# Gate and value up projections of a decoder's ConvFFN as 2x2 block products with seven half products, in 20 of 22 chunks per layer

## The chip, the cores and the metric

The kernel runs on one core of one Trainium2 chip. The metric is the device time of one execution in microseconds, lower is better. Times of runs are medians; the profile is one execution of the same program.

## What is computed

A step of a two-layer decoder trunk on 1024 prompt tokens and 8 sample tokens together (N = 1032 columns, features on the partitions, D = 1024 = 8 chunks of 128). The change concerns only the ConvFFN that ends each layer, D_FF = 2816 = 22 chunks of 128:

```
def conv_ffn(h, buf, w_up, dw, dwb, w_down):
    u = h @ w_up
    full = jnp.concatenate([buf.astype(u.dtype), u], axis=1)
    gt, val = jnp.split(causal_dwconv(full, dw) + dwb, 2, axis=-1)
    return (jax.nn.silu(gt) * val) @ w_down, full[:, -(FFN_CONV_W - 1):]
```

h is the RMS-normed input, the convolution has three taps in time, and the result is added to the residual X. All is fp32.

## The kernel before

Every large product is made of fp32r matmuls in three terms: each operand is split into a high part and the rest, and high x high, low x high and high x low are summed in PSUM (`three`, L483). A weight tile of 128 x 1024 is loaded by SP into `wraw` (two slots), cast by POOL to `Wh` (L454) and subtracted by POOL to `Wl` (L456). An up tile (one chunk of gate or of value, all 1032 columns) is 8 input chunks x 3 terms x 3 column groups of 344 = 72 matmuls, into three PSUM banks; two sets of banks alternate.

The FFN of a layer is 11 sections of two chunks. A section is four up tiles (`up`: gate, value, gate, value) and then, on PE, the down product of the section before (`down`: 8 output chunks x 2 x 3 terms x 3 groups = 144 matmuls). DVE evacuates each up tile into `ub` with the norm's factor, adds the two earlier taps (`cb<-ub,fp,cb`, a long one of 1024 columns and a short one of 8 per tap), multiplies gate and value, subtracts for the low part, and adds the down results to X (`xadd`). ACT does the last tap (`cb<-ub`), the Silu and the cast of the product to `Gh`. The order of each engine is the order in which the code is written; semaphores join them. The names that matter below: on PE `ffn`, `up`, `down`; on POOL `split`; on ACT `pair`; on DVE `section`, `evacuate`, `xadd`.

Of the kernel before, what the change touches and what calls it, by code (L numbers as in the profile page):

```python
# [23 lines left out]
F32 = mybir.dt.float32  # L24
# [6 lines left out]
P = 128  # L31
# [46 lines left out]
C_ID, C_TRI, C_ONE, C_LIM, C_EPS = 0, P, 2 * P, 3 * P, 4 * P  # L78
# [7 lines left out]
T_W1, T_W2 = 118, 134  # L86
T_WQ1, T_FFN1 = 142, 158
NT = 224


def build(nc, x_in, mem_in, wts, memw, cons, rope, selc, par, stc, stf0, stf1, stret,
          cache_k, cache_v, cmk, cmv, ptab,
          y, o_sbk, o_sbv, o_retp, o_rets, o_cvp, o_cvs, o_ffn0, o_ffn1, o_st0, o_st1, o_mk, o_mv):
    with ExitStack() as ctx:
# [34 lines left out]
        Wh = keep("Wh", [P, 2, 1024], F32R)  # L129
        Wl = keep("Wl", [P, 2, 1024], F32R)  # L130
        con = keep("con", [P, NCON])
        prm = keep("prm", [P, NPAR])
# [5 lines left out]
        dn, _ = layout([("acc_d", [P, N]), ("gap", [P, 424]), ("rst_d", [P, N])], tail)  # L138
# [9 lines left out]
        n_at = [sum(3 if k in DEFERRED else 1 for k in range(nk)) for nk in range(7)]  # L148
        C, _ = place("C", [P, KC, N], F32, x_at)
# [26 lines left out]
        def rst_of(nk):  # L176
# [68 lines left out]
        def ss(name):  # L245
# [11 lines left out]
            "xs_pm": 2, "xs_soft": 6, "xs_oh": 1, "f_dn": 6 * SEC, "g_lo": FC, "g_hi": FC,  # L257
            "f_fp": SEC, "f_gm": FC, "f_c": 16 * SEC, "f_sl": 3 * FC, "f_ft": 4 * SEC, "f_tl": SEC, "ld_stf": 16,
# [28 lines left out]
        F_W1 = F_FF0 + 6 * SEC  # L287
# [21 lines left out]
        def _(sp):  # L309
# [122 lines left out]
            ffn(1, T_FFN1, NT)  # L432
# [12 lines left out]
        def _(pool):  # L445
# [1839 lines left out]
```

## Time and profile before

| what | value |
|---|---|
| time, median of 3 runs (lowest, highest) | 3323.87 us (3321.55, 3325.44) |
| span of the profiled execution, first to last instruction | 3320.3 us |
| matmuls | 19166, PE busy 3187.2 us |
| DVE busy | 1901.6 us |
| ACT, POOL busy | 770.3, 778.4 us |
| granted TensorE clock, mean | 0.984 |

The profiled execution has no time of its own beside its span; the span lies 3.6 us under the median of the runs. Busy shares are averages over stages with other limits, so the FFN is read by its own stretches. A duration in the trace runs from an instruction's start to its end and includes what it waits for inside the engine; for matmuls, which overlap, the distance of starts is the price of one.

### The profile page before, as it was taken

The page shows a single profiled execution, that of the slowest core. Times are in us where ns is not written, and L with a number is a line of the kernel's source. Part 1 is how long each engine was busy: PE and PEld are TensorE (multiplying, and loading weights), DVE is VectorE, ACT ScalarE, POOL GpSimd, SP SyncE. Part 2 cuts the span into 40 slices and gives each one's busy share as a digit, 9 for nine tenths or more (in the row PEclk, how much of TensorE's full clock was granted, in tenths as well). Part 3 has the DMA queues.
Part 4 walks back from the last instruction along what each step waited for, and adds up shares of the span by engine and source line. Part 5 has one row for each costly group of instructions (what it writes and reads, how often), then busy time and mean ns, then how long its engine had stood idle before and what let it go on. Part 6 is the DMA issues. An engine that isn't in the chain of part 4 may idle for free.

```text
span 3320.3 us, 45267 instructions
## 1 busy us (share of the span) xinstructions
PE 3187.2 (96%) x19166; PEld 2955.8 (89%) x19166; DVE 1901.6 (57%) x2858; ACT 770.3 (23%) x1117; POOL 778.4 (23%) x424
## 2 busy tenths in 40 slices
PE   7999997799999999999999999799999999999998
PEld 7888887799589999999998877699579999999997
DVE  6655777552446555554557999652445645555457
ACT  4775222310222111111113222410122211111112
POOL 2112211132023333333332000132013333333331
PEclk9999998899999999999999999999999999999999
DMA  3111445324401111111112110123601111111112
GB/s 136 42 55 45 147 154 182 107 70 158 197 26 49 45 45 52 45 45 45 52 45 58 32 38 14 40 70 117 244 13 54 47 45 46 51 45 45 45 51 71
DMA packets 85756, 238.17 MB, mean 72 GB/s; under 512 B 15786, under 2 KB 23850, under 8 KB 83762
## 3 DMA queue, kind: packets, MB, share of 16 engines
q1 hardware_dynamic: 78226, 222.19, 20.1%
q10 hardware_dynamic: 7328, 13.09, 1.1%
q8 instruction: 151, 2.47, 0.3%
q14 instruction: 51, 0.42, 0.0%
HBM read 217.93 MB, written 17.32 MB: 71 GB/s over the span
## 4 chain that ended last, share of the span: by engine, by line
PE 80%; DVE 15%; issue 2%; DMA 1%; ACT 1%; SPq 0%; DVEq 0%; ACTq 0%
PE ps L483 66%; DVE ca L1413 3%; PE ps L874 2%; PE ps L797 2%; PE ps L785 2%; PE ps L851 2%; DVE tls L1417 1%; DVE X L1409 1%; PE ps L584 1%; PE ps L614 1%; DVE t L1409 1%; DVE junk L1615 1%; DVE Gl L1409 1%; PE ps L995 1%; DVE rst L1714 1%
## 5 line engine op out<-in xcount | busy, mean ns | idle before, releaser
L483 PE MATMUL ps<-Hh,Wh 128*128 128x344 f32 x3552 | 776.3, 327 | 41.6 <-DVE Hl L1409 17.0
L454 POOL CAST Wh<-wraw 128x1024 fp32r<-128x1024 f32 x210 | 223.1, 1063 | 2483.9 <-PE ps L483 2132.4
L483 PE MATMUL ps<-Hl,Wh 128*128 128x344 f32 x3552 | 759.1, 322 | 0.0
L483 PE MATMUL ps<-Hh,Wl 128*128 128x344 f32 x3552 | 755.7, 321 | 0.0
L483 PEld LDWEIGHTS ps<-Hh,Wh 128*128 128x128 f32 x3552 | 601.8, 190 | 69.3 <-issue 34.0
L483 PEld LDWEIGHTS ps<-Hl,Wh 128*128 128x128 f32 x3552 | 605.3, 190 | 0.0
L483 PEld LDWEIGHTS ps<-Hh,Wl 128*128 128x128 f32 x3552 | 597.8, 189 | 0.0
L456 POOL TENSOR_TENSOR Wl<-wraw,Wh 128x1024 fp32r<-128x1024 f32 x210 | 555.2, 2644 | 16.8
L1409 DVE TENSOR_TENSOR X<-ps,X 128x1032 f32<-128x1032 f32 (+1 forms) x216 | 246.8, 1150 | 288.7 <-PE ps L483 285.8
L1409 DVE TENSOR_TENSOR ub<-ps,rst_d 128x1032 f32<-128x1032 f32 x88 | 108.5, 1233 | 419.3 <-PE ps L483 236.5
L1042 ACT ACTIVATE cb<-ub,fp 128x1032 f32<-128x1032 f32 x88 | 110.1, 1251 | 968.6 <-DVE ub L1409 968.6
L1413 DVE SCALAR_TENSOR_TENSOR cb<-ub,fp,cb 128x1024 f32<-128x1024 f32 x176 | 274.0, 1557 | 93.6 <-ACT cb L1042 93.6
L483 PE MATMUL ps<-Gh,Wh 128*128 128x344 f32 x1008 | 216.4, 323 | 6.1 <-DVE X L1409 6.1
L483 PE MATMUL ps<-Gh,Wl 128*128 128x344 f32 x1008 | 214.6, 321 | 0.0
L483 PE MATMUL ps<-Gl,Wh 128*128 128x344 f32 x1008 | 214.4, 321 | 0.0
L483 PEld LDWEIGHTS ps<-Gh,Wh 128*128 128x128 f32 x1008 | 169.0, 189 | 12.1 <-DVE X L1409 12.1
L483 PEld LDWEIGHTS ps<-Gl,Wh 128*128 128x128 f32 x1008 | 170.4, 188 | 0.0
L483 PEld LDWEIGHTS ps<-Gh,Wl 128*128 128x128 f32 x1008 | 169.5, 188 | 0.0
L483 PE MATMUL ps<-Hh_s,Wh 128*128 128x344 f32 x768 | 164.7, 323 | 0.0
L483 PE MATMUL ps<-Hl_s,Wh 128*128 128x344 f32 x768 | 162.8, 320 | 0.0
L483 PE MATMUL ps<-Hh_s,Wl 128*128 128x344 f32 x768 | 162.2, 319 | 0.0
L1413 DVE SCALAR_TENSOR_TENSOR ca<-uu,cpar,ca 128x512 f32<-128x512 f32 (+1 forms) x232 | 155.1, 752 | 0.0
(272 smaller groups left out, 3465.4 us busy)
## 6 DMA issues: line engine op xcount, KB each, us to landing
wraw<-in_wts SPq DMA_DIRECT2D x224, 512.0 KB, 3.5
cc<-in_cmk SPq DMA_DIRECT2D x16, 1024.0 KB, 9.9
cc<-in_cmv SPq DMA_DIRECT2D x16, 1024.0 KB, 9.6
pg<-in_ck SPq DMA_DIRECT2D x48, 256.0 KB, 2.8
pg<-in_cv SPq DMA_DIRECT2D x48, 256.0 KB, 2.7
mwa<-in_memw SPq DMA_DIRECT2D x16, 512.0 KB, 7.6
mwb<-in_memw SPq DMA_DIRECT2D x16, 512.0 KB, 7.7
X<-in_x SPq DMA_DIRECT2D x6, 1032.0 KB, 6.7
```

The source lines that it names most:

```text
L454: pool.tensor_copy(Wh[:, j, :], wraw[:, j, :]).then_inc(w_hi, 1)
L456: pool.tensor_tensor(Wl[:, j, :], wraw[:, j, :], Wh[:, j, :].bitcast(F32), ALU.subtract).then_inc(w_split, 1)
L483: ins = mm(o, w[:, wcol[0], wcol[1]:wcol[1] + P], r, start=first and a == 0, stop=last and a == 2)
L584: mm(ps[:, 3 + u % 2, 0:w], k_[:, j * P:(j + 1) * P], q[:, q0:q0 + w], start=True, stop=True).then_inc(ss("sb_z"), 1)
L614: mm(ps[:, 6 + half, q0 - 512 * half:512], sb["svt"][:, j, :], sb["aa"][:, u % 2, 0:w], start=j == 4 * half + 3, stop=j == 0, skip_group_c ...
L785: ins = mm(ps[:, mk_bank(c), 0:MEM], mws[c % 4][:, k * P:(k + 1) * P], nmem["memT"][:, k, :], start=k == 0, stop=k == KC - 1)
L797: ins = mm(ps[:, 6 - 2 * half + m, :], nmem["memT"][:, 2 * kk + k, m * P:(m + 1) * P], mws[t % 4][:, k * 512:(k + 1) * 512], start=(kk == ...
L851: ins = mm(ps[:, (u % 2) * 2 + tt // 2, (tt % 2) * MEM:(tt % 2 + 1) * MEM], cr["qx"][:, 2 * hx + dc, (4 * half + tt) * P:(4 * half + tt + ...
L874: ins = mm(ps[:, 6 + dc, :], cr["mv"][:, m, (2 * hx + dc) * P:(2 * hx + dc + 1) * P], at["pT"][:, u % 2, m, :], start=m == 0, stop=m == MT ...
L1042: ins = act.activation(out, in_, f, **kw)
L1409: ins = dve.tensor_tensor(out, a, b, op)
L1413: ins = dve.scalar_tensor_tensor(out=out, in0=in0, scalar=scalar, in1=in1, op0=op0, op1=op1)
```

## The change

In both layers chunks 0 and 1 are still computed as before (four up tiles). For chunks 2 to 21 gate and value of a chunk are one product of a 2x2 block matrix (gate, value by upper and lower half of D) with a 2x2 block matrix (halves of D by halves of the 1032 columns). Strassen's scheme makes it from seven products of half size instead of eight: a half product is 4 input chunks x 3 terms x 2 column groups of 258 = 24 matmuls, so an up is 168 matmuls of 258 columns instead of 144 of 344.

What comes with it:

- Sums of the input: before the first such up, DVE and ACT form three sums of input blocks (`Th`, `Tl`) and the difference that replaces the second half of `Hh`, `Hl` (`sums`, `sums_lo`, `first_sum`, `first_sum_lo` on DVE; `upper`, `sums_hi`, `first_sum_hi` on ACT).
- Sums of the weights: four per up, each 128 x 512, on POOL, in place in `wraw` (now four units of 512 columns).
- Weights: a block of 128 x 512 at a time, in a ring of three blocks `b` (in the space of `Wh` and `Wl`). ACT casts the high part (`high`), POOL subtracts the low part (`low`); PE counts blocks that it has used (`b_used`). ACT may cast block b when block b-3 has been used.
- PSUM: an up fills all eight banks (parts A to D, two banks each); three of the seven half products add to a part that another has begun. ACT copies two parts to `ub` between, DVE makes eight operations (`combine`) where it had two evacuations.
- Down products: 8 output chunks x 2 x 3 terms x 4 groups of 258 = 192 matmuls instead of 144 of 344; in the very last one of the kernel 344 stays.
- Order: per two chunks, up(2i) with the taps of chunk 2i-1 beside it, down(i-1) with the taps of chunk 2i beside it, up(2i+1) with no taps beside it; at the end up(20) and up(21), both with taps, and two downs.

The core of the diff:

```diff
@@ PE
+                def half_product(b, s, xs, fresh):
+                    blk = block_of(b)
+                    pe.wait_ge(*of_layer(l, "b_lo", b + 1))
+                    for k in range(KH):
+                        for a, (w, x) in enumerate(((0, 0), (0, 1), (HW, 0))):
+                            for g in range(2):
+                                ins = mm(ps[:, 2 * s + g, 0:NQ], blk[:, w + k * P:w + (k + 1) * P],
...
+                    ins.then_inc(ss("b_used"), 1)
+                def up(q, bank):
+                    n, f = q - 2, up_block(q)
+                    bank("A")
+                    half_product(f, 0, of_x(0, 0), True)
+                    bank("B")
...
+                    half_product(f + 1, 1, of_sums(T4), True)
+                    bank("C")
...
+                    half_product(f + 2, 2, of_x(0, 1), True)
+                    bank("D")
+                    half_product(f + 3, 3, of_sums(T2), True)
+                    pe.wait_ge(*of_layer(l, "up_copy", 2 * n + 1))
+                    half_product(f + 4, 0, of_x(KH, 0), False)
+                    pe.wait_ge(*of_layer(l, "up_ev", 8 * n + UP_EV.index("u2") + 1))
+                    half_product(f + 5, 3, of_sums(T3), False)
+                    pe.wait_ge(*of_layer(l, "up_copy", 2 * n + 2))
+                    half_product(f + 6, 2, of_x(KH, 1), False)
@@ POOL
+                def low(b, u):
+                    blk = block_of(b)
+                    pool.wait_ge(*of_layer(l, "b_hi", b + 1))
+                    pool.tensor_tensor(blk[:, HW:2 * HW], units[u], blk[:, 0:HW].bitcast(F32),
+                                       ALU.subtract).then_inc(ss("b_lo"), 1)
...
+                def up(q):
...
+                    low(f, 0)
+                    low(f + 1, 3)
...
+                    sum_of(u3, u2, u3, ALU.add)
...
+                    sum_of(u2, u0, u2, ALU.subtract)
+                    low(f + 2, 3)
...
+                    sum_of(u3, u3, u0, ALU.subtract)
...
+                    low(f + 3, 3)
+                    low(f + 4, 1)
...
+                    sum_of(u1, u1, u3, ALU.subtract)
+                    low(f + 5, 2)
...
+                    low(f + 6, 1)
@@ ACT
+                def copy_p1(q):
+                    act.wait_ge(*of_layer(l, "f_conv", conv_at(q - 1, "gate_last")))
+                    act.wait_ge(*of_layer(l, "b_used", up_block(q) + 1))
+                    fn(halved(ub[:, 0, 2:N + 2], 0), part(0), ACT.Copy, ss("up_copy"))
...
+                def up(q, c):
+                    f = up_block(q)
+                    high(f + 2)
+                    if c is not None:
+                        first_tap(c, 1)
+                    copy_p1(q)
+                    if c is not None:
+                        gate(c)
+                    high(f + 3)
+                    high(f + 4)
+                    high(f + 5)
+                    copy_p5(q)
+                    if c is not None:
+                        product_hi(c)
+                        if c % 2:
+                            last_tokens(c)
+                    high(f + 6)
+                    high(f + 7)
+                    high(f + 8)
+                    first_tap(q, 0)
@@ DVE
+                def up(q, c):
+                    if c is not None:
+                        for v in range(2):
+                            for n in range(2):
+                                tap(c, v, n)
+                        gated(c)
+                        gated_lo(c)
+                    combine(q)
...
+                for i in range(1, 10):
+                    up(2 * i, 2 * i - 1)
+                    down(i - 1, 2 * i)
+                    up(2 * i + 1, None)
+                up(20, 19)
+                up(21, 20)
+                down(9, 21)
```

How the order on two engines changes. ACT first. Before, it does a chunk in four rows, and nothing that PE reads as a weight (cb: tap rows, Gh: high part of the product):

```order
L1042 ACTIVATE cb<-ub,fp 128x1032 [waits set_free0,f_gm,f_fp]
L1042 ACTIVATE cb<-ub,fp 128x1032 [waits set_free1]
L1042 ACTIVATE cb<-cb 128x1032 [waits f_c]
L1042 ACTIVATE Gh<-gf 128x1032 [waits tile_done,f_gm]
L1042 ACTIVATE cb<-ub,fp 128x1032 [waits set_free0,f_gm,f_fp]
```

In the change, during an up with taps (row_...: tap rows; Wh, Wl: the ring of weight blocks; ub<-ps: the two copies out of PSUM):

```order
L1325 ACTIVATE Wh<-wraw 128x512 [waits b_used,s_sum]
L1325 ACTIVATE row_149<-ub,prm 128x1032 [waits b_used,up_ev]
L1325 ACTIVATE ub<-ps 128x516 [waits b_used,f_conv]
L1325 ACTIVATE row_148<-row_148 128x1032 [waits f_conv]
L1325 ACTIVATE Wh<-wraw 128x512 [waits b_used,s_sum]
L1325 ACTIVATE Wl<-wraw 128x512 [waits b_used,ld_u1]
L1325 ACTIVATE Wh<-wraw 128x512 [waits b_used,s_sum]
L1325 ACTIVATE ub<-ps 128x516 [waits b_used]
L1325 ACTIVATE rowr_156<-row_149 128x1032 [waits f_conv]
```

The cast of the fourth weight block of an up now stands behind a copy and a Silu, both of which wait for `f_conv`, the taps on DVE.

DVE before, one chunk's gate and value in a section (evacuation, two taps with their short rows, copy of the last tokens, then the next evacuation):

```order
L1409 TENSOR_TENSOR ub<-ps,rst_d 128x1032 [waits f_ft,tile_done,f_fp]
L1413 SCALAR_TENSOR_TENSOR cb<-ub,fp,cb 128x1024 [waits f_sl]
L1413 SCALAR_TENSOR_TENSOR cb<-fp,cb 128x8
L1413 SCALAR_TENSOR_TENSOR cb<-ub,fp,cb 128x1024 [waits f_c]
L1413 SCALAR_TENSOR_TENSOR cb<-fp,cb 128x8 [waits f_c]
L1417 COPY ftl<-ub 128x10
L1409 TENSOR_TENSOR ub<-ps,rst_d 128x1032 [waits f_ft,tile_done]
```

In the change, the combine of an up without taps and the first taps of that chunk behind it (u2, c11, u3, c22, c21, mb, c12, ma in this order):

```order
L1825 TENSOR_TENSOR ub<-ps,ub 128x516 [waits b_used,up_copy]
L1825 TENSOR_TENSOR ub<-ps,rst_d 128x516 [waits b_used]
L1825 TENSOR_TENSOR ub<-ps,ub 128x516 [waits b_used]
L1825 TENSOR_TENSOR ub<-ub 128x516 [waits up_copy,up_ev]
L1825 TENSOR_TENSOR ub<-ps,ub 128x516
L1825 TENSOR_TENSOR ub<-ub,rst_d 128x1032 [waits up_ev]
L1825 TENSOR_TENSOR ub<-ps,ub 128x516 [waits b_used,up_ev]
L1825 TENSOR_TENSOR ub<-ub,rst_d 128x516 [waits up_ev]
L1829 SCALAR_TENSOR_TENSOR row_150<-ub,prm,row_150 128x1024 [waits ld_stf,f_act]
```

The taps of a chunk now start only behind the last two of the eight operations, which wait for the up's last half product, so they fall into the next up (or down) on PE.

## Rows read from the trace of the kernel before

**Rows 1.** The chain that ended last, shares by engine and by line (page, part 4).
```profile
PE 80%; DVE 15%; issue 2%; DMA 1%; ACT 1%; SPq 0%; DVEq 0%; ACTq 0%
```

**Rows 2.** Windows over one section and over nine in each layer, columns as in the first line.
```profile
core 0: us, PE busy (x) PEld busy (x) DVE busy (x) ACT busy (x) POOL busy (x), PEclk, DMA share, GB/s
1142.85:1211.55 68.70, 68.50 (x435) 68.22 (x433) 35.45 (x40) 9.06 (x8) 21.71 (x12) 1.00 0.15 47
1142.85:1761.35 618.50, 616.56 (x3890) 614.01 (x3889) 319.37 (x352) 81.47 (x72) 195.31 (x108) 1.00 0.15 47
2650.90:3269.20 618.30, 616.50 (x3889) 613.95 (x3889) 318.94 (x352) 81.46 (x72) 195.46 (x108) 1.00 0.15 47
```

**Rows 3.** Timeline of PE inside the FFN: start us, length us, instruction, count.
```profile
1199.37 0.64 PE L483 MATMUL ps<-Gl,Wh 128*128 128x344 f32 x3
1199.84 0.64 PE L483 MATMUL ps<-Gh,Wl 128*128 128x344 f32 x3
...
1201.27 0.64 PE L483 MATMUL ps<-Gh,Wl 128*128 128x344 f32 x3
```

**Rows 4.** Timeline of PE in the attention stage, fp32r matmuls of 256 columns.
```profile
75.71 0.28 PE L598 MATMUL ps<-sph,next 128*128 128x256 f32 x1
75.83 0.28 PE L598 MATMUL ps<-spl,next 128*128 128x256 f32 x1
75.95 0.34 PE L604 MATMUL ps<-sph,own 128*128 128x384 f32 x1
```

**Rows 5.** Groups of DVE instructions by shape: count, busy us, mean ns, idle before.
```profile
L1409 DVE TENSOR_TENSOR X<-ps,X 128x1032 f32<-128x1032 f32 x192 | 234.5, 1230 | 285.8 <-PE ps L483 285.8
L1409 DVE TENSOR_TENSOR Hl_s<-ps,Hh_s 128x512 fp32r<-128x512 f32 x32 | 22.1, 692 | 44.2 <-ACT Hh_s L1042 43.7
L1409 DVE TENSOR_TENSOR spl<-lg,sph 128x512 fp32r<-128x512 f32 x24 | 16.6, 693 | 5.6 <-ACT sph L1042 4.2
L1417 DVE COPY ftl<-ub 128x10 f32<-128x10 f32 x88 | 14.3, 162 | 0.0
```

**Rows 6.** Groups of ACT instructions by shape.
```profile
L1042 ACT ACTIVATE cb<-ub,fp 128x1032 f32<-128x1032 f32 x88 | 110.1, 1251 | 968.6 <-DVE ub L1409 968.6
L1042 ACT ACTIVATE cb<-cb 128x1032 f32<-128x1032 f32 x44 | 46.3, 1052 | 0.0
L1042 ACT ACTIVATE Hh_s<-ps 128x512 fp32r<-128x512 f32 x32 | 19.3, 605 | 16.7 <-PE ps L874 15.2
```

**Rows 7.** Timeline of POOL in a section (start us, length us).
```profile
1160.84 1.04 POOL L454 CAST Wh<-wraw 128x1024 fp32r<-128x1024 f32 x1 [7.80 <-PE ps L483]
1161.96 2.41 POOL L456 TENSOR_TENSOR Wl<-wraw,Wh 128x1024 fp32r<-128x1024 f32 x1
```

**Rows 8.** Timeline of DVE beside it.
```profile
1160.80 1.23 DVE L1409 TENSOR_TENSOR ub<-ps,rst_d 128x1032 f32<-128x1032 f32 x1 [10.01 <-issue]
1163.43 2.01 DVE L1413 SCALAR_TENSOR_TENSOR cb<-ub,fp,cb 128x1024 f32<-128x1024 f32 x1 [1.40 <-ACT cb L1042]
1165.37 0.21 DVE L1413 SCALAR_TENSOR_TENSOR cb<-fp,cb 128x8 f32<-128x8 f32 x1
1165.50 1.27 DVE L1413 SCALAR_TENSOR_TENSOR cb<-ub,fp,cb 128x1024 f32<-128x1024 f32 x1
```

**Rows 9.** Timeline of PE where it stood idle: FFN end of each layer, and an early stage.
```profile
1786.91 0.74 PE L483 MATMUL ps<-Gh,Wh 128*128 128x344 f32 x3 [1.98 <-DVE X L1409]
3277.21 0.40 PE L963 MATMUL ps<-Gh,Wh 128*128 128x344 f32 x1 [1.53 <-DVE X L1409]
45.02 0.74 PE L483 MATMUL ps<-Hh,Wh 128*128 128x344 f32 x3 [2.83 <-DVE k L1409]
45.60 0.64 PE L483 MATMUL ps<-Hl,Wh 128*128 128x344 f32 x3
```

**Rows 10.** Windows behind the idle stretch at 1784.9, columns as in Rows 2.
```profile
1786.00:1790.00 4.00, 3.09 (x15) 3.09 (x16) 4.00 (x4) 2.74 (x3) 0.00 (x0) 0.79 0.00 0
1790.00:1794.00 4.00, 4.00 (x22) 4.00 (x22) 4.00 (x5) 2.66 (x4) 0.00 (x0) 0.79 0.00 0
```

**Rows 11.** Timeline of DVE at the start of layer 0's FFN.
```profile
1049.96 2.30 DVE L1454 RECIPROCAL rst_d<-rst_d 128x344 f32<-128x344 f32 x1 [2.38 <-ACT rst_d L1042]
```

**Rows 12.** Window over the first four up tiles of layer 0.
```profile
1033.20:1080.50 47.30, 47.30 (x297) 46.70 (x296) 36.74 (x31) 12.34 (x12) 16.22 (x8) 1.00 0.21 64
```

**Rows 13.** Weight loads (page, part 6): count, KB each, us to landing.
```profile
wraw<-in_wts SPq DMA_DIRECT2D x224, 512.0 KB, 3.5
```

More of the change, by code:

```diff
@@ L802, in spread @@
                 def spread(b):
+                    if l and b == 0:
+                        pe.wait_ge(ss("zeroed"), 8)
                     for n in (2 * b, 2 * b + 1):
@@ new lines, in down @@
+                def down(i, c):
+                    f = down_block(i)
+                    high(f + 2)
+                    first_tap(c, 1)
+                    gate(c)
+                    high(f + 3)
+                    if i < 9:
+                        high(f + 4)
+                    product_hi(c)
+                    if c % 2:
+                        last_tokens(c)
+                    if i < 9:
+                        high(f + 5)
+                    else:
+                        for b in range(NB_RING, NB):
+                            high(b)
@@ new lines, in ffn @@
+                upper(0)
+                roots(nk)
+                sums_hi(0)
+                upper(1)
+                sums_hi(1)
+                upper(2)
+                first_tap(0, 0)
+                first_tap(0, 1)
+                gate(0)
+                sums_hi(2)
+                product_hi(0)
+                upper(3)
+                sums_hi(3)
+                high(0)
+                high(1)
+                first_tap(1, 0)
+                first_sum_hi()
+                for i in range(1, 10):
+                    up(2 * i, 2 * i - 1)
+                    down(i - 1, 2 * i)
+                    up(2 * i + 1, None)
@@ L1916, in ffn @@
-                section(0, 0, t0, lambda n: None)
-                for r in range(0, SEC // 2):
-                    for j in (1, 2):
-                        section(2 * r + j, j % 2, 12 * r + (t0 + 4 + 6 * (j - 1)),
-                                lambda n: xadd(n, 2 * r + (j - 1), 12 * r + (t0 + 8 + 6 * (j - 1))))
+                gcol = PCOL["g_ffn"] + KC * l
+                pcol = PCOL[f"ffn{l}"]
+                s1, ub = rows[1], ff["ub"]
+                rst = dn["rst_d"][:, :]
+                ubr = [ub[:, v, 2:N + 2] for v in range(2)]
@@ new lines, in down @@
+                def down(i, c):
+                    tap(c, 0, 0)
+                    xadd(i, 0)
+                    tap(c, 0, 1)
+                    xadd(i, 1)
+                    tap(c, 1, 0)
+                    xadd(i, 2)
+                    tap(c, 1, 1)
+                    xadd(i, 3)
+                    gated(c)
+                    xadd(i, 4)
+                    gated_lo(c)
+                    for m in range(5, 8):
+                        xadd(i, m)
+                sums(0)
+                reciprocals(nk)
@@ new lines, in ffn @@
+                dve.memset(ub[:, :, 0:2], 0.0)
+                sums_lo(0)
+                evacuate(0, 0)
+                sums(1)
+                sums_lo(1)
+                evacuate(0, 1)
+                for v in range(2):
+                    for n in range(2):
+                        tap(0, v, n)
+                sums(2)
+                gated(0)
+                sums_lo(2)
+                gated_lo(0)
+                sums(3)
+                evacuate(1, 0)
+                sums_lo(3)
```

610 lines of the change are left out of this document (436 added, 174 removed).

## The prediction

> **What bounds the kernel now.** I read the chain of waits first: PE holds 80% of it [rows 1], so only what PE does or waits for counts. Then the windows of the FFN, the only part that is changed: a section takes 68.70 us, nine of them 618.50 and 618.30 in the two layers, with PE busy in all but 2 us of it, the granted clock 1.00, DVE busy half of the time and POOL a third [rows 2]. So a section is 432 matmuls one behind another: 9 matmuls in 1201.27 - 1199.84 = 1.43 us, 0.1587 each [rows 3]; 432 x 0.1587 = 68.6. Other engines have slack here, but the change gives them more to do in a shorter time, so I read next what one piece of each costs [rows 5 to 7] and what DVE and POOL do to each other [rows 7, 8].
>
> **The terms.** Sum against the span, 3320.3; the median of the runs is 3.6 above it.
>
> *Fewer columns.* An up before is 144 x 0.1587 = 22.85 us. What a matmul of 258 costs the trace does not show; fp32r matmuls of 256 stand 0.12 us apart (75.71, 75.83, 75.95) [rows 4], and 0.1587 x 258/344 = 0.119. So the price goes by columns; I take 0.119. Upper bound: everything above 344 columns at 2.4 GHz (143.3 ns) is fixed, 15.4 ns, then 0.123. Lower bound 0.117, the two rows' rounding. An up is then 168 x 0.119 = 20.0 us, 2.86 less (an eighth), 40 of them: **-114**. Down products: 192 x 0.119 = 22.85 against 144 x 0.1587 = 22.85: **0**.
>
> The Trainium skill (TensorE: Matmul & The Clock Gate, section Back-to-back issue gap) gives N/2.4 + 2.5 ns for matmuls in a row. The trace does not agree, 158.7 ns for 344 against 145.8; by the page an up saves 144 x 145.8 - 168 x 110.0 = 2.5 us, and 40 would save 101 and not 114, an estimate.
>
> *Ups with taps.* Per layer, nine of the pairs plus the last two ups, that is 11 ups (22 in all), run beside the taps of the chunk before. Set 0 where PE starts such an up; a half product is 24 x 0.119 = 2.86, so the fourth, block f+3, is due at 8.57. It needs POOL's `low(f+3)`, behind ACT's cast `high(f+3)`, behind `gate(c)` and `copy_p1`, behind the gate taps on DVE, behind ma, behind c12, which waits for the last half product of the up before. With nothing in the way: c12 from 0.25, 0.69 [rows 5]; ma 0.65; two long taps at 1.27 [rows 8], two short ones 0.21, a copy 0.16, each started 0.07 before the last one ends, to 4.7; copy 0.6, Silu 1.05, cast 0.6 [rows 6] with 0.1 for each hand-over, to 7.2; `low`, half of POOL's 2.41 [rows 7], so 1.2 to 1.35; PE about 8.6. Just in time, with no slack.
>
> But POOL is not out of the way. The long tap at 1163.43 takes 2.01 us, ending 1.07 after POOL's subtraction has ended (1161.96 + 2.41 = 1164.37); the one at 1165.50, with POOL idle, takes 1.27. The evacuation out of PSUM at 1160.80 lies beside a cast and takes its usual 1.23 [rows 7, 8]. So a DVE operation with both tensors in SBUF and a POOL operation exclude each other for their whole length, in order of arrival. The Trainium skill (SBUF — State Buffer, section Who interferes with whom) states this as an exclusive lock on a port pair; the trace agrees. It speaks against this change: in this very stretch POOL has two weight sums, `low(f+2)`, the third sum and `low(f+3)`, and `low(f+1)` just ahead, and every DVE operation of the chain but c12 is of the excluded kind. The four POOL operations between 0 and the end of the gate taps add 4 x 1.15 = 4.6, less some 0.8 that passes beside c12 and waits on ACT: f+3 starts at 12.4 in place of 8.6. Bounds: 3.0 (one sum falls ahead of ma) to 4.7 (the next tap stands before `low(f+3)` too). I take 3.8. Behind f+3 DVE still has two taps, gated and gated_lo before u2, which the sixth half product waits for: by the same count it is done at 17.8, PE wants it at 12.4 + 2 x 2.86 = 18.1, so it is hidden, barely. 22 x 3.8 = **+84** (66 to 103).
>
> *The clock.* PE idles some 3 us in each of these. After an idle stretch of 1.98 us the clock stood at 1.2 GHz, the lower of its two levels, for a part of the next two windows, mean 0.79 in 4 + 4 us [rows 9, 10], so 0.21 x 8 = 1.7 us of work are lost. After one of 2.83 us it did not fall: the next nine matmuls have their usual 0.47 a triple [rows 9]. I take half of 22 x 1.7: **+18** (0 to 37).
>
> *Ups without taps* (18). POOL alone must be in time: after a down, two lows, two sums and `low(f+2)` in a row, ready 1 us early, f+3 0.3 us early. **0**, but no cover if POOL's 512 columns take more than 1.35.
>
> *Downs beside taps* (20). DVE has a tap with its short row (1.4 to 1.55) and an X add (1.23 [rows 5]) per output chunk of 2.86, and X adds free the banks that PE waits for two chunks later; slack is 0.5 to 0.9, and POOL takes three lows in between; at the start c21, behind c22, may be late by 0.7. About 1.0 each: **+20** (0 to 40).
>
> *Start of a layer.* The third reciprocal ends at 1052.3 [rows 11], the four old up tiles at 1080.5 [rows 12]: 28 us, in which DVE has 20 of the new operations of 516 columns with their lows and differences (29 x 0.69 [rows 5] = 20), four evacuations (4.9), the taps of chunk 0 (5.7) and its product (2.4), 33 in all, and swaps its rows with ACT. About 6 late: **+12** (0 to 24).
>
> *End of a layer.* Before, PE waits for X at the last down 1.98 and 1.53 us [rows 9], and 1.7 by the clock. Now the last chunk's product is made beside down(9). **-5**.
>
> *Nothing:* the loads, twice as many of half the size, land in about 3.5 us [rows 13] and are issued 6 us or more ahead; ACT's casts (0.6 each) fit beside PE, apart from the chain above; SP's waits follow POOL's order. The cover is POOL being in time.
>
> Sum: -114 + 84 + 18 + 20 + 12 - 5 = **+15**: 3335 for the span, **3339** for the median.
>
> **Rivals.**
> 1. *The exclusion hardly costs* (faster). If POOL's operations fall beside DVE's waits on ACT and its PSUM operations, the fourth half product is on time, the clock stays up: -114 + 5 + 10 + 10 - 5 = -94, 3230; with half of the waits and no loss of clock -114 + 42 + 10 + 10 - 5 = -57, 3267. For it: over two chunks POOL (26 x 1.2 = 31) and DVE's excluded operations (23) fill 54 of 63 us, so there is room on the mean. Against: within an up with taps they want 14 + 11 = 25 of 20 us, and the ring lets POOL work only two blocks ahead.
> 2. *A matmul has a fixed part* (slower). At 0.123: ups -88, downs +16; the chain on DVE stays at 12.4 while the due time moves to 8.9, so +77; with 18, 16, 12, -5: +46, 3370. For it: the overhead of 344 columns could be either kind. Against: the 256-column rows.
> 3. *Weights come late* (slower). The raw units are summed in place, and each is loaded again only when POOL has let it go. It decides if a landing takes over some 6 us; then each of 40 ups waits some 2 us more: +95, 3419. Against: 3.5 us for loads twice the size [rows 13].
>
> **How the numbers follow.** Forecast case 57%, its own range 3295 to 3390 (the stall bounds, not all at one end); rival 1 26%; rival 2 10%; rival 3 7%. A run can tell 0.2%, 6.6 us, from no change. The forecast case is slower by more than that in 40 of its 57, within it in 11, faster in 6; with the rivals: faster 0.32, same 0.11, slower 0.57. The range starts in the half-way form of rival 1, leaving its full form and a little more out below, and ends between rivals 2 and 3: 3260 to 3410.
>
> **What would show it.** Starts of 258-column matmuls 0.119 apart; in each up with taps one idle stretch of PE of 3 to 4 us ahead of the fourth half product, released by POOL's subtraction, and such ups near 24 us against 20 for those without; DVE's long taps near 2 us on the mean there, and not 1.27; windows with a clock under 1.00 behind the idle stretches. Wrong if the taps stay at 1.3 us and PE runs through (rival 1), if the starts are 0.123 apart (rival 2), or if PE's waits end on loads (rival 3).

## The result, and the profile after

The changed kernel takes **3367.94 us** (median of 4 runs, 3362.41 to 3375.57), the kernel before 3324.60 beside it (4 runs): ratio 1.0132, interval 1.0116 to 1.0148. It is slower, as forecast (3339), and inside the range, but by 43 us and not by 15. The profiled execution took 3365.26, with a span of 3363.3, 43.0 over that of before, so the sum below is made against 43.

The windows of the changed kernel, columns as in Rows 2: first the nine sections of each layer that follow its first up, then one section, and in it a down, an up without taps and an up with taps; last an up with taps in layer 0.

```profile
1122.48:1745.92 623.44, 592.87 (x4754) 586.47 (x4753) 414.23 (x433) 197.41 (x270) 360.13 (x234) 0.98 0.14 47
2653.14:3271.29 618.15, 586.77 (x4754) 579.79 (x4753) 415.94 (x433) 197.40 (x270) 361.89 (x234) 0.99 0.14 47
2653.14:2721.56 68.42, 64.81 (x531) 63.99 (x529) 46.20 (x49) 21.93 (x30) 40.50 (x26) 1.00 0.15 48
2721.56:2745.12 23.56, 23.55 (x195) 23.24 (x193) 20.41 (x22) 6.95 (x8) 5.52 (x4) 1.00 0.10 35
2745.12:2765.39 20.27, 20.27 (x170) 20.27 (x169) 5.18 (x7) 5.41 (x9) 15.39 (x12) 1.00 0.16 54
2765.39:2789.95 24.56, 20.99 (x170) 20.42 (x169) 20.59 (x21) 9.57 (x13) 19.58 (x11) 1.00 0.17 56
1235.62:1262.31 26.69, 23.42 (x170) 23.06 (x169) 20.73 (x21) 9.57 (x13) 18.62 (x11) 0.87 0.15 51
```

A section takes 68.42, where it took 68.70 [rows 2]. In the kernel before, the two ups and the down of a section took:

```profile
1149.18:1194.64 45.46, 45.46 (x290) 45.46 (x289) 18.47 (x23) 5.78 (x5) 13.82 (x8) 1.00 0.16 47
1194.64:1217.87 23.23, 23.02 (x147) 22.74 (x145) 16.99 (x16) 3.28 (x3) 7.89 (x4) 1.00 0.14 46
```

So an up took 22.73 and the down 23.23, and what an up without taps gains (20.27), an up with taps (24.56) and the down (23.56) lose. With the clock down (granted 0.87), an up with taps takes 26.69. Nine sections take as long as before in layer 1 and 5 us more in layer 0.

Inside an up with taps (start 2765.39), timelines of PE, DVE, POOL and ACT:

```profile
2765.15 0.64 PE L1124 MATMUL ps<-Hh,Wh 128*128 128x258 f32 x4
2765.63 0.40 PE L1124 MATMUL ps<-Hl,Wh 128*128 128x258 f32 x2
...
2771.62 0.48 PE L1124 MATMUL ps<-Hh,Wh 128*128 128x258 f32 x2 [0.27 <-POOL Wh L614]
...
2777.73 0.48 PE L1124 MATMUL ps<-Th,Wh 128*128 128x258 f32 x2 [2.97 <-POOL Wh L614]
...
2784.07 0.51 PE L1124 MATMUL ps<-Th,Wh 128*128 128x258 f32 x2 [0.32 <-DVE ub L1825]
...
2767.01 1.07 DVE L1825 TENSOR_TENSOR ub<-ub,rst_d 128x516 f32<-128x516 f32 x1
2768.00 2.32 DVE L1829 SCALAR_TENSOR_TENSOR row<-ub,prm,row 128x1024 f32<-128x1024 f32 x1
2770.25 1.25 DVE L1829 SCALAR_TENSOR_TENSOR row<-stf,prm,row 128x8 f32<-128x8 f32 x1
2771.42 1.27 DVE L1829 SCALAR_TENSOR_TENSOR row<-ub,prm,row 128x1024 f32<-128x1024 f32 x1
2772.61 1.24 DVE L1829 SCALAR_TENSOR_TENSOR row<-stf,prm,row 128x8 f32<-128x8 f32 x1
...
2765.42 3.82 POOL L619 TENSOR_TENSOR wraw<-wraw 128x512 f32<-128x512 f32 x2
2769.19 2.28 POOL L614 TENSOR_TENSOR Wh<-wraw,Wh 128x512 fp32r<-128x512 f32 x1
2771.55 2.28 POOL L619 TENSOR_TENSOR wraw<-wraw 128x512 f32<-128x512 f32 x1
2776.19 1.40 POOL L614 TENSOR_TENSOR Wh<-wraw,Wh 128x512 fp32r<-128x512 f32 x1 [2.35 <-ACT Wh L1325]
...
2773.97 0.60 ACT L1325 ACTIVATE ub<-ps 128x516 f32<-128x516 f32 x1 [4.56 <-DVE ftl L1833]
2774.47 1.05 ACT L1325 ACTIVATE row<-row 128x1032 f32<-128x1032 f32 x1
2775.42 0.62 ACT L1325 ACTIVATE Wh<-wraw 128x512 fp32r<-128x512 f32 x1
```

The chain is the one forecast: ma 2767.01, gate taps to 2773.85, copy, Silu, cast, `low(f+3)` at 2776.19, and the fourth half product starts at 2777.73, 12.34 after the up's start (forecast 12.4). An operation of 8 columns takes 1.25, since it waits for POOL's to end. Two waits were not forecast: 0.27 of idle time ahead of the third half product (2771.62), 0.32 ahead of the sixth (2784.07). By the distance of starts, which is what counts, the third is 0.45 late, the fourth 3.2 and the sixth 0.5. Four matmuls take 0.48 from start to start (2765.15, 2765.63): 0.120 each. Of PE's waits grouped by releaser (us in all, times, longest), this is the largest in the kernel:

```profile
PE ps L1124 <- POOL Wh L614: 72.4, 42, 3.3
```

Three more places: the first up of a layer (PE), the down of section 10 in layer 0 (PE), and, outside the FFN, the LayerNorm behind the convolution (DVE, then PE).

```profile
1089.18 0.48 PE L1124 MATMUL ps<-Hh,Wh 128*128 128x258 f32 x2 [3.29 <-POOL Wh L614]
1097.13 0.77 PE L1124 MATMUL ps<-Th,Wl 128*128 128x258 f32 x2 [3.32 <-issue]
1108.19 0.80 PE L1124 MATMUL ps<-Th,Wh 128*128 128x258 f32 x2 [3.22 <-POOL Wh L614]
...
1807.51 3.17 PE L1196 MATMUL ps<-rowr,lb 128*128 128x258 f32 x24 [0.68 <-DVE X L1825]
...
2112.47 0.91 DVE L2616 MEMSET selr<- 128x1024 f32 x1 [2.39 <-PEq L361]
2113.41 2.46 DVE L1825 TENSOR_TENSOR selr<-con 8x1024 fp32r<-8x1024 f32 x2
...
2118.38 2.06 PE L1305 MATMUL ps<-lsq,con 128*128 128x344 f32 x3 [6.24 <-ACT lsq L1325]
```

The last three rows belong to a part of the diff that the forecast passed over: the FFN's new tiles lie on the table `selr`, which layer 1 needs again, so DVE builds it anew while PE waits for the LayerNorm.

By stages, from one set of norm sums on PE to the next: layer 0's FFN 762.5 before, 783.0 now; the convolution stage 417.0 and 421.9; from layer 1's FFN to the end 770.5 and 784.4. The other +3.6 lie in stages that the change leaves alone; in 14 other executions the first FFN's sums came at 1038.0 to 1050.2, so this is chance. Below, "the FFN" is the sum of both, up to PE's last matmul: 1520.3 before, 1554.8 now, 1562.4 in another execution of the same FFN code (e8). Of the 34.5 between the first two only 4.8 lie in the windows of nine sections, which come out nearly even; some 30 lie ahead of and behind them, in the first up of each layer, with its waits and the lower clock, and in the last two ups and downs.

### The profile page after: what moved, and what is told of

It reads as the page before. It is cut to its first block, busy times and chain, and to the rows that moved or that the text cites. A ratio compares the mean times of both kernels' runs of the same rounds, so it can differ in the third digit from the quotient of the medians.

```text
span 3363.3 us, 51204 instructions
## 1 busy us (share of the span) xinstructions
PE 3141.3 (93%) x21134; PEld 2895.9 (86%) x21134; DVE 2164.8 (64%) x3099; ACT 1058.7 (31%) x1605; POOL 1145.4 (34%) x704
## 4 chain that ended last, share of the span: by engine, by line
PE 70%; DVE 20%; issue 5%; ACT 2%; DMA 2%; POOL 1%; SPq 0%; DVEq 0%; ACTq 0%; PEldq 0%; POOLq 0%; PEld 0%
PE ps L686 25%; PE ps L1124 17%; PE ps L1196 14%; DVE row L1829 4%; DVE ca L1829 4%; DVE ub L1825 2%; PE ps L1081 2%; PE ps L1002 2%; PE ps L990 2%; PE ps L1058 2%; PE ps L819 1%; PE ps L789 1%; DVE row L1825 1%; DVE t L1825 1%; DVE junk L2031 1%
## 5 line engine op out<-in xcount | busy, mean ns | idle before, releaser
L614 POOL TENSOR_TENSOR Wh<-wraw,Wh 128x512 fp32r<-128x512 f32 x240 | 364.3, 1523 | 425.8 <-ACT Wh L1325 425.8
L686 PE MATMUL ps<-Hh,Wh 128*128 128x344 f32 x1632 | 368.4, 334 | 42.4 <-DVE Hl L1825 17.6
L1825 DVE TENSOR_TENSOR X<-ps,X 128x1032 f32<-128x1032 f32 (+1 forms) x216 | 247.6, 1147 | 229.0 <-PE ps L686 157.9
L686 PE MATMUL ps<-Hl,Wh 128*128 128x344 f32 x1632 | 349.9, 323 | 0.0
L686 PE MATMUL ps<-Hh,Wl 128*128 128x344 f32 x1632 | 347.8, 322 | 0.0
L1124 PE MATMUL ps<-Hh,Wh 128*128 128x258 f32 x1888 | 323.1, 285 | 12.2 <-POOL Wh L614 12.1
L686 PEld LDWEIGHTS ps<-Hl,Wh 128*128 128x128 f32 x1632 | 279.6, 191 | 0.0
L686 PEld LDWEIGHTS ps<-Hh,Wl 128*128 128x128 f32 x1632 | 275.6, 190 | 0.0
L619 POOL TENSOR_TENSOR wraw<-wraw 128x512 f32<-128x512 f32 x160 | 269.1, 1682 | 17.7
L1196 PE MATMUL ps<-rowr,Wh 128*128 128x258 f32 x2016 | 266.1, 283 | 0.0
L603 POOL TENSOR_TENSOR Wl<-wraw,Wh 128x1024 fp32r<-128x1024 f32 x86 | 235.1, 2734 | 6.9
```

The costliest lines, as they stand in the source:

```text
L603: pool.tensor_tensor(Wl[:, j, :], wraw[:, j, :], Wh[:, j, :].bitcast(F32), ALU.subtract).then_inc(w_split, 1)
L614: pool.tensor_tensor(blk[:, HW:2 * HW], units[u], blk[:, 0:HW].bitcast(F32), ALU.subtract).then_inc(ss("b_lo"), 1)
L619: pool.tensor_tensor(out, a, b, op).then_inc(ss("s_sum"), 1)
L686: ins = mm(o, w[:, wcol[0], wcol[1]:wcol[1] + P], r, start=first and a == 0, stop=last and a == 2)
L1124: ins = mm(ps[:, 2 * s + g, 0:NQ], blk[:, w + k * P:w + (k + 1) * P], xs[x][:, k, g * NQ:(g + 1) * NQ], start=fresh and k == 0 and a == 0, ...
L1196: ins = mm(ps[:, 4 * (m % 2) + g, 0:NQ], block_of(b)[:, w + col:w + col + P], G[x][:, g * NQ:(g + 1) * NQ], start=kk == 0 and a == 0, stop ...
```

## The experiments

Starts are measured from an up's first matmul, in an up with taps; a span is that of the one profiled execution of each edit. Four executions of the changed kernel have spans of 3360.4 to 3373.5, so a difference of a few us between two spans says little; the starts inside the ups, which repeat from up to up, mostly to 0.05, say more. Of the fourteen spans forecast by theory A only that of e9 came out in its interval.

**e1: ACT's order.**

```diff
@@ ACT up, with taps
-  first_tap(c,1); copy_p1(q); gate(c); high(f+3); high(f+4)
+  first_tap(c,1); high(f+3); high(f+4); copy_p1(q); gate(c)
```

> Edit: in an up with taps ACT makes the casts of the fourth and fifth weight block ahead of the copy out of PSUM and the Silu, which wait for the gate taps. In the changed kernel's profile such an up (at 2765 us) has its fourth half product 12.4 us after its start, 3.3 late, and the sixth another 0.5 late behind u2. Theory A (two walls: ACT's order is the first, the taps on DVE, which trade turns with POOL and end in u2, are the second, 0.6 us behind): the fourth starts at 10.5 to 11.7 in place of 12.4, behind POOL's third sum that ends at 8.5, and what is gained there is lost again ahead of the sixth, which goes on starting at 18.2 to 18.8; span 3350 to 3365. Rival (ACT's order is the whole of the wait): the stall ahead of the fourth goes from 3.3 to under 1 us, nothing takes its place, 22 x 2.5 = 55 less, about 3308. Rival (POOL is behind by itself): no change, 3363.

Span 3383.4, 20 *more* and outside the 3350 to 3365. The fourth starts at 11.0, as expected, but the sixth at 19.7, a full 1.0 later than in the changed kernel: `low(f+4)` and the fourth sum, let go earlier, now run between the value taps that end in u2. PE in such an up:

```profile
2782.14 0.48 PE L1124 MATMUL ps<-Th,Wh 128*128 128x258 f32 x2 [1.64 <-POOL Wh L614]
2790.83 0.51 PE L1124 MATMUL ps<-Th,Wh 128*128 128x258 f32 x2 [2.68 <-DVE ub L1828]
...
2791.47 1.06 PE L1124 MATMUL ps<-Th,Wh 128*128 128x258 f32 x4
2792.33 0.63 PE L1124 MATMUL ps<-Tl,Wh 128*128 128x258 f32 x2
```

Four matmuls behind the second wait take 0.86 from start to start (2791.47, 2792.33) and not 0.48: the lower clock (granted 0.52 between 2791.2 and 2794.6). Two walls, then, but the second is not fixed: it moves with POOL's order.

**e2: the second weight sum later.**

```diff
@@ POOL up
-  sum_of(u2, u0, u2, ALU.subtract); low(f + 2, 3); sum_of(u3, u3, u0, ALU.subtract); low(f + 3, 3); low(f + 4, 1)
+  low(f + 2, 3); sum_of(u3, u3, u0, ALU.subtract); low(f + 3, 3); low(f + 4, 1); sum_of(u2, u0, u2, ALU.subtract)
```

> Edit: POOL's second weight sum, which only the sixth half product needs, is made behind the subtractions of the fourth and fifth block and no longer ahead of those of the third and fourth. Theory A (DVE and POOL take turns, so each POOL operation ahead of the end of the gate taps costs the chain its whole length, 1.15 us): the fourth half product starts at about 11.3 in place of 12.4, the wait of 0.55 ahead of the third goes, u2 comes earlier by up to 1; 22 x 1.2 to 1.6 less, and some of the clock: span 3322 to 3338. Rival (the chain on DVE and ACT has its length without POOL): the wait ahead of the third goes, the fourth starts where it does: 22 x 0.0 to 0.1 less, 3361.

Span 3354.5. The third in time and the fourth at 11.30, both as expected; but the sixth starts at 18.9 in every up, 0.2 later than in the changed kernel. Between them the half product behind the stall takes 2.96 in some ups and up to 4.5 in others, by the clock, without a difference to the sixth, which u2 lets go. So the gain ahead of the first wall is lost at the second, and an up takes 24.8 throughout where it was 24.6 to 26.9. The span is 8.8 less, where 25 to 41 were expected.

**e3: weight sums over 8 columns; e4: no short rows.**

```diff
@@ e3, POOL sum_of
-  pool.tensor_tensor(out, a, b, op)
+  pool.tensor_tensor(out[:, 0:8], a[:, 0:8], b[:, 0:8], op)
@@ e4, DVE tap
-  stt(row[:, 0:T], ub[:, v, n:n + T], ...); stt(row[:, T:N], ff["stf"][...], ...)
+  stt(row[:, 0:T], ub[:, v, n:n + T], ...).then_inc(ss("f_conv"), 2)
```

> Leaves out: the four weight sums of each up are made over 8 columns of 512 only, so the weights of four of the seven half products are not the right ones; every wait stays. Theory A: of four POOL operations that stand in the chain to the fourth half product three are gone, 3 x 1.15 = 3.4, so it starts at 9.0 to 9.5, 0 to 0.5 late; DVE's short rows of 8 columns take 0.2 us where they took 1.25; with the clock 22 x 3.2 + 15 = 85 less, span about 3278. Rival (the exclusion costs little, the wait is that of DVE and ACT alone): stall still over 2 us, span over 3335.

> Leaves out: the short rows, the earlier taps of the 8 sample columns, four DVE operations of 8 columns per chunk; their semaphore counts are given by the long taps. Theory A (a short row costs the chain its turn, i.e. one POOL operation of 1.15 and itself, 1.2 in all, not its own 0.2): the two of the gate taps take 2.3 us off the chain; the fourth half product starts at about 10.1, 0.9 late, span 3363 - 22 x 2.3 - 5 to 15 of clock = 3297 to 3308. Rival (it costs its own length): 22 x 0.3 = 7 less, 3356.

e3: span 3289.8, the fourth at 9.97 and no longer 12.34 (9.0 to 9.5 was expected), ups of 21.6: POOL's sums make 2.4 of its delay. That POOL is late by itself, without DVE, is no explanation: in the changed kernel it stands idle for 2.35 ahead of `low(f+3)`, until ACT's cast. e4: span 3355.5, the rival's 3356, but partly by luck: at a full clock an up takes 24.0, 0.6 less than in the changed kernel, and 18 of the 20 ups with taps behind the layers' first lose the clock, where 11 did. The fourth starts at 12.19. DVE and POOL in e4, start of an up at 2758.17:

```profile
2760.79 4.54 DVE L2320 SCALAR_TENSOR_TENSOR row<-ub,prm,row 128x1024 f32<-128x1024 f32 x2
2765.25 1.26 DVE L1833 COPY ftl<-ub 128x10 f32<-128x10 f32 x1
...
2761.98 2.27 POOL L614 TENSOR_TENSOR Wh<-wraw,Wh 128x512 fp32r<-128x512 f32 x1
2764.33 2.15 POOL L619 TENSOR_TENSOR wraw<-wraw 128x512 f32<-128x512 f32 x1
```

With the short rows gone, the copy of 10 columns, 0.16 before, takes 1.26: the turn passes to whatever is next. So the price is set by how many POOL operations fall between, not by how many DVE operations there are, and a short row costs about its own length: with all four gone the sixth half product starts 0.6 earlier. My expectation had that wrong; the forecast, which counted POOL's, had it right.

**e5: three moves together; e6: one of them alone.** e5 has the edits of e1 and e2 and this one, e6 this one alone:

```diff
@@ DVE up, with taps
-  gated(c); gated_lo(c); tt_(v1, part(3), g0, ALU.add, ss("up_ev"))
+  tt_(v1, part(3), g0, ALU.add, ss("up_ev")); gated(c); gated_lo(c)
```

> Edit: three moves together: the two casts ahead of the copy and the Silu (first run), the second weight sum later (second run), and u2 ahead of the product of gate and value instead of behind its low part. Theory A, as the first four runs left it (in an up with taps DVE's operations in SBUF and POOL's run one at a time; what counts is the sum of both that stands ahead of an event, in the order of the queues, and there are two events that PE waits for, low(f+3) and u2): ahead of low(f+3) stand low(f+2), the third sum and two to three DVE operations, so the fourth half product starts at 8.9 to 9.8; ahead of u2 stand four POOL operations (4.6) and the taps with their short rows (6.9) from 1.7 on, 13.2 to 14.4, where the sixth is due at 14.5. An up with taps 20.3 to 21.6 in place of 24.6 to 26.9, the clock stays up: span 3265 to 3290. Rival (POOL and DVE together have more than an up's 20.2 us to do, so a third wall comes at once): the waits move to the seventh half product or to the up or down behind, and the span stays over 3320.

> Edit: u2 alone ahead of the product of gate and value; ACT and POOL as in the changed kernel. Theory A: the fourth half product is as late as in the changed kernel (12.3), since nothing ahead of it moved; only the wait ahead of the sixth, 0.5 us in 9 of 22 ups, goes: 4 to 5 us, span 3355 to 3362. Rival (u2 is the first wall): 22 x 3 less.

e5: span 3306.9. The fourth at 9.97, the sixth 1.05 late (at 16.95) behind POOL's `low(f+5)`; an up with taps 22.8, the clock at 0.981. Better than before the change, but between theory and rival. e6: the fourth where it was, the wait ahead of the sixth gone; the span, 3371.2 at a clock of 0.967 and outside the 3355 to 3362, says nothing, since two executions of one FFN differ by 7.6.

**e7: downs with 344 columns; e8: `selr` built at the convolution's start.**

```diff
@@ e7, PE down (xadd accordingly)
-  for g in range(4): mm(ps[:, 4 * (m % 2) + g, 0:NQ], ...)
+  for g in range(GRP): mm(ps[:, 4 * (m % 2) + g, 0:GN], ...)
@@ e8, DVE
-  convolve(KC - 1, 1, False); end_stage(...); dve.memset(selr, 0.0); tt_(selr, ...)
+  dve.memset(selr, 0.0); tt_(selr, ...); conv_parameters(0, 0)
```

> Edit: all down products with three groups of 344 columns as before the change, the ups as in the change. A down of 192 matmuls of 258 takes 23.54 to 23.62 in the changed kernel's profile (0.1228 per matmul). Theory A (a matmul has a part of about 0.0155 that does not shrink with its columns): 144 x 0.1587 = 22.85 to 22.9, so 0.7 less in each of 21 downs, 14 to 15 us, and X adds of three banks take the time of before: span 3347 to 3350. Rival (the price goes by the columns, the 0.7 is waiting for X adds or taps): downs stay at 23.5, 3363.

> Edit: the table selr, whose space the changed FFN takes and which the change therefore builds anew between the convolution and its LayerNorm (0.91 + 2.46 us on DVE, PE idle for 6.24), is built at the start of the convolution stage instead. Theory A (a cost of the change outside the FFN that the forecast did not have): the LayerNorm's PE rows start 3.4 us earlier and its 48 matmuls take 13.7 us as before the change and not 16.7; the convolution hides the building: span 3356 to 3360. Rival (that stage's longer time is a matter of the execution, not of selr): no difference.

A down of e7, columns as in Rows 2:

```profile
2720.13:2743.47 23.34, 23.14 (x146) 22.57 (x145) 20.36 (x22) 6.95 (x8) 5.57 (x4) 1.00 0.11 35
```

The expectation took a down before the change for 22.9; it took 23.24 on the mean, so the change cost a down 0.33 and not 0.67. By the prices of the ups (0.1579 before, 0.1205 now, worked out below) 144 matmuls are 22.7 and 192 are 23.1: 0.4 is the price of the matmuls, theory A at half its size. The rest of a down, where PE waits for X adds, is 0.5 before the change, 0.4 in the changed kernel and 0.6 in e7, so e7 gets back only 0.2 (span 3360.2). e8: PE's wait ahead of the LayerNorm is 2.62 for 6.24, the stage 418.8 for 421.9: 3.1 back of 4.9. In e10 to e14, which have this edit too, the stage takes 417.0 to 417.9, so less than 1 of it is left. The span of e8, 3371.2, missed its interval: its FFN takes 7.6 more than the changed kernel's, at a lower clock, and the stages ahead of it 3.1.

```profile
2123.01 3.77 PE L1305 MATMUL ps<-lsq,con 128*128 128x344 f32 x8 [2.62 <-ACT lsq L1325]
```

**e9: PE kept busy in the stall.**

```diff
@@ PE up, with taps
   bank("D")
+  for a in range(12):
+      for g in range(2):
+          mm(ps[:, 6 + g, 0:NQ], HA[0][:, 0, 0:P], HA[0][:, 0, g * NQ:(g + 1) * NQ], start=True, stop=True)
   half_product(f + 3, 3, of_sums(T2), True)
```

> Edit to the changed kernel: in each up with taps PE runs 24 more matmuls of 258 columns ahead of the fourth half product, into the two banks that this one then starts afresh (2.9 us, in the 3.2 in which it waits); nothing else moves and the result is the same. Theory A (what is left of the forecast's error is the clock: the slow matmuls behind the waits are TensorE at the lower of its two levels, because it stood idle): the fourth half product goes on starting at 12.3 to 12.4, the half products behind it take 2.9 us and not up to 4.5, ups with taps 24.5 to 24.7 throughout where they are 24.6 to 26.9, so 15 to 25 less: span 3338 to 3350, clock over 0.98. Rival (they are slow for another reason, or the busy engine falls back as well): ups up to 26.9 stay, 3360 or more.

Span 3346.2, in the interval. Nine sections, columns as in Rows 2:

```profile
2639.24:3257.00 617.76, 611.22 (x4986) 603.37 (x4985) 417.84 (x435) 198.36 (x271) 365.93 (x235) 1.00 0.15 47
```

The clock is 1.00 and a section takes 68.1 to 68.5 throughout, in both layers, with 24 useless matmuls in each. The FFN takes 1540.2, 15 to 22 less: that is the price of the clock. What is left of it is in the first up of each layer, where the granted clock up to the third half product is still 0.78.

**e10 and e11: towards a better version.** Both have the edits of e5, e7 and e8.

```diff
@@ e10 and e11, POOL up
-  sum_of(u1, u1, u3, ALU.subtract); low(f + 5, 2); low(f + 6, 1)
+  low(f + 5, 2); sum_of(u1, u1, u3, ALU.subtract); low(f + 6, 1)
@@ e11, DVE up, with taps
+  dve.wait_ge(*of_layer(l, "b_lo", up_block(q) + 3))
   tap(c, 0, 0)
```

> Edit: the three moves of the fifth run, one more (the subtraction of the sixth weight block ahead of the fourth weight sum), downs with 344 columns and the early selr. Theory A (one queue of DVE's and POOL's operations in SBUF, in order of arrival): in the fifth run the sixth half product waited 1.05 for its subtraction, which stood behind the fourth sum and the product of gate and value; now it is in time, and the wait ahead of the fourth, 1.3, stays. Up with taps 21.6 to 22.0 for 22.8 (22 x 1 = 22 less than 3307), downs 4 less, selr 3 less: span 3273 to 3285, 1.2 to 1.5% under the kernel before. Rival (the two engines' sum of work is the wall): the wait moves to the seventh half product, ups stay at 22.8, 3298.

> Edit to the version of the tenth run: in an up with taps DVE waits, ahead of its first long tap, until POOL has subtracted the third weight block, which now arrives 0.3 us behind that tap and stands 1.0 for it. Theory A (order of arrival): low(f+2) 2.9 to 4.0, the tap behind it, the third sum and low(f+3) each about 1 earlier: the fourth half product at 9.0 in place of 9.97, u2 some 1 later at 14.4, still in time: 22 x 0.9 = 20 less than the tenth run. Rival (what POOL gains DVE loses, and u2 is the wall at once): the sixth waits instead, no gain or 5 to 20 more.

e10: 0.9952 of the time of the kernel before (0.9935 to 0.9968), span 3305.3. The sixth waits 0.7, the seventh 0.6; the up is 23.0: the rival's case, and a little more than its 3298. e11: 1.0043 (1.0029 to 1.0058), span 3331.8. The fourth starts at 9.15, nearly in time, and the gain is lost at the seventh, 2.2 late: the rival's kind, but at another half product than the sixth, and 26 more where it had 5 to 20.

**e12 to e14.** e12 changes one thing in e10, e13 one in e12, e14 one in e13.

```diff
@@ e12, the first sum of an up with taps: POOL, then DVE combine of the up before
-  sum_of(u3, u2, u3, ALU.add)
+  tt_(units[3], units[2], units[3], ALU.add, ss("s_sum"))
@@ e13, ACT up
-  product_hi(c); high(f + 6); high(f + 7)
+  high(f + 6); product_hi(c); high(f + 7)
@@ e14, DVE up, with taps
-  gated_lo(c); tt_(v0, part(0), halved(rst, 0), ALU.mult, ss("up_ev"))
+  tt_(v0, part(0), halved(rst, 0), ALU.mult, ss("up_ev")); gated_lo(c)
```

> Edit to the version of the tenth run: the first weight sum of an up with taps is made by DVE, between mb and c12, and no longer by POOL behind DVE's mb. Theory A (the wall is the sum of what DVE and POOL do in SBUF in an up with taps, one at a time): the sum costs DVE 0.65 where it cost POOL 1.1, and ends at 1.7 in place of 2.14, so low(f+2) ends about 1 earlier and the third sum too: the fourth half product at 8.9 to 9.4 for 9.97, the waits ahead of the sixth and seventh, 0.7 and 0.6, shrink by about half; up with taps 21.6 to 22.2 for 22.9, and 20 of 22 have it: span 3280 to 3293. Rival (DVE's queue is the wall, not the shared access): c12, ma and all taps come 0.65 later, u2 and the sixth half product too: 3305 to 3318.

> Edit to the twelfth run's kernel: ACT casts the seventh weight block ahead of the high part of the product (product_hi), behind which it stood until 18.0 us after the up's start though its weight sum was ready at 15.9. Theory A (once the third, fourth and sixth are in time, the wait of 2.2 ahead of the seventh is again the order on ACT, as the 3.2 of the changed kernel was; the shared access still has room): low(f+6) ends at 18.1 in place of 20.5, the seventh half product is in time, an up with taps 21.2 to 21.6, no clock is lost: span 3268 to 3282, 1.2 to 1.6% under the kernel before. Rival (DVE and POOL together have no room left; whatever is moved ahead sends another late): the wait goes to the first half product of the up or down behind or to the sixth, span 3300 or more.

> Edit to the thirteenth run's kernel: in an up with taps DVE makes c11 (out of PSUM, 0.69) ahead of the product's low part, in the 1.1 us in which it waits there for ACT, and no longer behind it. In the thirteenth run the wait of 1.75 stands ahead of the first matmul of the down, which needs the bank that c21 frees; c21 stands behind c22, and c22 (in SBUF) arrived 0.12 us behind POOL's subtraction at 20.42 and waited 1.3 for it. Theory A (order of arrival): u3 and c22 come 0.6 earlier, c22 is ahead of that subtraction, c21 ends at about 20.9, before PE is done at 21.4; the down starts in time: 18 x 1.75 = 31 less, span 3275 to 3287. Rival (no room): the wait goes on to the down's later chunks or to the next up, span 3300 or more.

e12: 1.0016 (1.0006 to 1.0025), span 3321.5, over the intervals of both; the fourth at 8.90, as theory A had it, but the seventh 2.2 late. e13: 0.9970 (0.9957 to 0.9983), span 3311.0; the seventh in time, and 1.6 of idle PE at the start of the down, as its rival had it. DVE, POOL and PE there:

```profile
2951.41 1.73 DVE L1829 TENSOR_TENSOR ub<-ub 128x516 f32<-128x516 f32 x1
...
2951.29 1.29 POOL L614 TENSOR_TENSOR Wh<-wraw,Wh 128x512 fp32r<-128x512 f32 x1
...
2954.00 1.66 PE L1197 MATMUL ps<-rowr,Wl 128*128 128x344 f32 x9 [1.59 <-DVE ub L1829]
```

c22 came 0.12 behind POOL's subtraction, waited it out, and with it c21, whose bank PE wanted. e14, where it comes 0.6 earlier: **0.9900** (0.9883 to 0.9918), span 3291.0, 4 over its interval; 0.34 is left of that wait, and of the twenty ups with taps behind the layers' first, sixteen take 21.4 to 22.1, the others up to 23.7. So neither theory holds whole: the order of arrival decides each wait, and each could be moved away, but most moves made another operation late, by up to 2.2.

## Why the prediction was right in kind and short in size

| term | forecast | measured in the changed kernel |
|---|---|---|
| fewer columns, 40 ups | -114 | -99: 40 x (20.25 - 22.73) |
| waits in 22 ups with taps | +84 | +95: 22 x (24.57 - 20.25), clock up |
| clock | +18 | +20 |
| downs | +20 | +10: 21 x 0.33, and 2.9 at X adds in section 10 |
| start of a layer | +12 | +16 |
| end of a layer | -5 | -7 |
| selr | not seen | +5 |
| stages left alone | 0 | +4 |

The measured terms add up to 44, against 43.0 of the span; that they nearly meet shows nothing, since the end is what the others leave of the FFN's 34.5. The clock's 20 is what sections, last and first ups take over their length at a full clock (9.9 + 1.9 + 8.3); the start is PE's waits at the first, second and third half product of the two first ups (3.4 + 4.1 and 3.5 + 5.2).

- **Bound, chain and exclusion: right.** The fourth half product was due to start at 12.4 and starts at 12.34, released by POOL. Its own term was too large (22 x 3.2 = 70 for 84), since PE comes there later than forecast. The Trainium skill (SBUF — State Buffer, section Who interferes with whom) has the exclusion as a lock; the rows agree, and e4 adds that the turn goes to whatever DVE does next. One sign did not come: the long taps are not near 2 us on the mean, but 2.32 once and 1.27 three times in the up above, since POOL's turns fall ahead of the short rows, 1.25 in place of 0.21. The sum of the chain is the one forecast.
- **The step that failed first: "So the price goes by columns; I take 0.119."** The term was -114 and is -99, the largest miss. An up before took 22.73 for its 144 matmuls, 0.1579 each, and an up without taps takes 20.25 for 168, 0.1205 each, where 258/344 of 0.1579 would be 0.1184. Between the two widths lie 0.435 ns a column, so some 8 ns of a matmul do not shrink with its columns (157.9 - 344 x 0.435): half of rival 2's 15.4. The forecast read its 0.1587 in a down product [rows 3], and 432 x 0.1587 = 68.6 met the section's 68.70 by luck: at 0.1579 the matmuls make 68.2, and the other 0.5 are the down's waits for X adds. By the Trainium skill (TensorE: Matmul & The Clock Gate, section Back-to-back issue gap) 258 columns would take 110.0 ns; the trace does not agree, and the section itself calls its rule that of an isolated matmul, other than a stream with weight loads. The saving by that rule, 2.5 us an up in the prediction's estimate, agrees with the 2.48 measured.
- **The step that failed second: the waits were counted ahead of the fourth half product alone.** The sixth was "hidden, barely", and the third was not looked at. They start 0.5 and 0.45 late, and the up is 4.3 longer than one without taps, not 3.8: +11.
- **"the FFN, the only part that is changed": wrong.** The diff also rebuilds `selr`, +5, which e8 takes back for the most part.
- **Clock and ends: about right, the clock partly by luck.** The forecast let half of the stalls lose the clock, since of two stalls in the kernel before one had; here 11 of 20 do, and in e8, with the same FFN, 15 of 20, for 7.6 more. e9 measures the clock as 15 to 22 against 18.
- **Downs: in the range, for another reason.** I had priced the matmuls at 0 and the waits at 1.0 each; the matmuls cost 0.4, and the waits for X adds are no longer than the 0.5 that was there before.
- **Rivals.** Rival 1 (hardly costs) is refuted by e3: without POOL's sums 76 us of the FFN go. Rival 3 (late weights): in ups and downs PE's waits end on POOL or DVE, none on a load. Rival 2 is half true.

The forecast was a small difference of two large sums, -119 and +134. Misses of 15 (columns), 11 (waits) and 9 (what it had not seen), less 10 at the downs, and smaller ones, made +15 into +43; each term had the right sign, but the size of their difference was not safe.

## What to carry to other kernels

When an algorithm saves an eighth of the matmuls and pays with elementwise work on two engines that exclude each other, take the price of a matmul where nothing waits, since the saving is small against it, and work out for each of PE's waits which operations arrive ahead of it, in the order of the queues, and not the engines' mean load; removing one wait lets other operations run earlier and so delays a third. Here seven such moves, most found in the timeline of the run before, with 344-column downs and an early `selr`, turned 1.3% slower into 1.0% faster. And read the whole diff for tiles that lose their place: what is rebuilt elsewhere counts too.

## What was not expected of the hardware

The same wait can cost PE its clock or not. Windows of the changed kernel behind the wait ahead of the fourth half product, columns as in Rows 2, of an up in layer 0 and of one in layer 1:

```profile
1248.00:1252.00 4.00, 4.00 (x19) 4.00 (x20) 2.87 (x2) 1.06 (x1) 3.92 (x3) 0.50 0.03 5
2778.00:2782.00 4.00, 4.00 (x35) 4.00 (x34) 2.87 (x2) 1.70 (x2) 3.92 (x3) 1.00 0.03 5
```

In both PE had waited 3.2, behind the same work; in the first it then ran at the lower of its two levels for the whole window (0.50), in the second at the higher. Of the ten ups with taps behind the first in each layer three kept the clock in layer 0 and six in layer 1, and between two executions of one FFN this made 7.6 us. Those that kept it follow one another (chunks 16, 18 and 20; then 4 to 12, and 20), so it is hardly drawn anew for each. What decides it was not tried; that it takes the idle PE, e9 shows.
